# Strassen products for part of the FFN output projections of a two-layer decoder step

## What was changed

Inner tiles 8 to 15 of output tiles 2 to 7 are computed, for each pair of output tiles, as a 2x2x2 Strassen product in Winograd's form: output pair x inner fours x token halves. Seven products of 4 x 3 matmuls stand in for eight. Tiles 0 and 1 stay as they were. The sums of the tokens (`fo_tokens`, four groups of four sums, each split into high and low parts) are formed once per layer, during tiles 0 and 1; the four sums of the weights are formed per pair, in PSUM banks `aux` 1 to 3. Bank `aux` 0 collects products that belong to several outputs, and VectorE adds it to `h` between them. The blocks of a pair are taken in another order, the second block of both tiles first, and the loops are written out. The diff, without the loads and the semaphores' counts:

```diff
+FO_ORDER = [(m, c) for m in range(2) for c in range(3)]
+for m in range(2, DT, 2):
+    FO_ORDER += [(m, 1), (m + 1, 1), (m, 0), (m, 2), (m + 1, 0), (m + 1, 2)]
+FO_T = [[0, 1, 10, 11], [12, 13, 14, 15], [2, 6, 3, 7], [4, 8, 5, 9]]
...
+        fo_t = Region("fot", x_at)("t", [P, FT - 6, 2, HALF], F32R)
+        fo_f = Region("fof", x_at)("f", [P, FT - 6, 2, HALF])
+        fo_w = Region("fow", u_at)("w", [P, 2, 2, 512], F32R)
+
+        def fo_low(j, q):
+            return fo_t[:, FO_T[j][q // 2], q % 2]
+
+        def fo_plain(j, q):
+            return fo_f[:, FO_T[j][q // 2], q % 2]
+
+        def fo_high(j, q):
+            return fo_t[:, FO_T[j][2 + q // 2], q % 2]
...
+                def fo_hi_block(n):
+                    hi(Pos(b_out + n), 128 * len(FO_K[FO_ORDER[n][1]]))
+
+                def fo_hi_tokens(j):
+                    act.wait_ge(fo_sum, fo_part_n(fo_sum, layer, 1) - 12 + 4 * j)
+                    for q in range(4):
+                        nc.scalar.activation(fo_high(j, q), fo_plain(j, q), ACT.Copy).then_inc(fo_hi, 1)
+
+                def fo_square(m):
+                    act.wait_ge(h_ok, n_h0 + 8 + m + 1)
+                    if g_next is None:
+                        return
+                    if m == 0:
+                        nc.scalar.activation(ssq[:], h[:, 0, :], ACT.Square).then_inc(sq_done, 1)
+                    else:
+                        act.wait_ge(ssq_done, s_base + 8 + m)
+                        nc.scalar.activation(sq[:], h[:, m, :], ACT.Square).then_inc(sq_done, 1)
+
+                fo_hi_tokens(0)
+                fo_hi_block(3)
+                fo_square(0)
+                fo_hi_block(4)
+                fo_hi_tokens(1)
+                fo_hi_block(5)
+                fo_hi_tokens(2)
+                fo_hi_tokens(3)
+                for p in range(1, DT // 2):
+                    n, got = 6 * p, fo_part_n(fo_sum, layer, p)
+                    fo_hi_block(n)
+                    act.wait_ge(fo_sum, got + 2)
+                    nc.scalar.activation(fo_w[:, 0, 0], aux[:, 1], ACT.Copy).then_inc(fo_hi, 1)
+                    act.wait_ge(fo_sum, got + 3)
+                    nc.scalar.activation(fo_w[:, 1, 0], aux[:, 2], ACT.Copy).then_inc(fo_hi, 1)
+                    fo_square(2 * p - 1)
+                    pos = Pos(b_out + n + 1)
+                    act.wait_ge(block_done, b_out + n)
+                    act.wait_ge(w_in[pos.slot], 16 * pos.lap + 16)
+                    nc.scalar.activation(w_hi[:, 1, 512:1024], w_raw[:, pos.slot, 512:1024], ACT.Copy).then_inc(hi_done, 1)
+                    act.wait_ge(fo_sum, got + 4)
+                    nc.scalar.activation(w_hi[:, 1, 0:512], aux[:, 1], ACT.Copy).then_inc(fo_hi, 1)
+                    act.wait_ge(fo_ps, fo_ps_n(layer, p) + 2)
+                    nc.scalar.activation(fo_w[:, 0, 0], aux[:, 3], ACT.Copy).then_inc(fo_hi, 1)
+                    fo_hi_block(n + 2)
+                    fo_hi_block(n + 3)
+                    if g_next is not None and p == DT // 2 - 1:
+                        for m in range(DT - 2):
                             gain_hi(xh, m, g_next)
-                body(0, False)
-                body(1, g_next is None)
+                    fo_hi_block(n + 4)
+                    fo_square(2 * p)
+                    if g_next is not None and p == DT // 2 - 1:
+                        gain_hi(xh, DT - 2, g_next)
+                    fo_hi_block(n + 5)
...
+                def fo_tokens(j):
+
+                    got = fo_part_n(fo_sum, layer, 1) - 16 + 4 * j
+                    b1, b2 = halves(gx[:, 2 + j]), halves(gx[:, 6 + j])
+                    dve.wait_ge(gh_ok, FT * (layer + 1))
+                    dve.wait_ge(glo_ok, FT * (layer + 1))
+                    t1, t2, t3, t4 = [fo_plain(j, q) for q in range(4)]
+                    dve.wait_ge(fo_sum, got)
+                    nc.vector.tensor_tensor(t1, b1[:, 1], b1[:, 0], ALU.subtract).then_inc(fo_sum, 1)
+                    nc.vector.tensor_tensor(t3, b2[:, 1], b1[:, 1], ALU.subtract).then_inc(fo_sum, 1)
+                    dve.wait_ge(fo_sum, got + 1)
+                    nc.vector.tensor_tensor(t2, b2[:, 1], t1, ALU.subtract).then_inc(fo_sum, 1)
+                    dve.wait_ge(fo_sum, got + 3)
+                    nc.vector.tensor_tensor(t4, b2[:, 0], t2, ALU.subtract).then_inc(fo_sum, 1)
+                    for q in range(4):
+                        dve.wait_ge(fo_hi, fo_part_n(fo_hi, layer, 1) - 15 + 4 * j + q)
+                        nc.vector.tensor_tensor(fo_low(j, q), fo_plain(j, q), fo_high(j, q).bitcast(F32), ALU.subtract)\
+                            .then_inc(fo_lo, 1)
+
+                fo_tokens(0)
+                fo_lo_block(3)
+                fo_add(0)
+                fo_lo_block(4)
+                fo_tokens(1)
+                fo_lo_block(5)
+                fo_tokens(2)
+                fo_tokens(3)
+                for p in range(1, DT // 2):
+                    n, m0, m1 = 6 * p, 2 * p, 2 * p + 1
+                    got, high, read, ps = fo_part_n(fo_sum, layer, p), fo_part_n(fo_hi, layer, p), fo_read_n(layer, p), fo_ps_n(layer, p)
+                    w0, w1 = Pos(b_out + n), Pos(b_out + n + 1)
+                    r0, r1 = w_raw[:, w0.slot], w_raw[:, w1.slot]
+                    c22 = acc[:, (t_out + m1) % 2, 1]
+
+                    def part_lo(q, to, bank, up):
+                        dve.wait_ge(fo_hi, high + q)
+                        nc.vector.tensor_tensor(to, bank, up.bitcast(F32), ALU.subtract).then_inc(fo_lo, 1)
+
+                    fo_lo_block(n)
+                    dve.wait_ge(w_in[w1.slot], 16 * w1.lap + 16)
+                    dve.wait_ge(fo_lo, fo_part_n(fo_lo, layer, p))
+                    nc.vector.tensor_tensor(aux[:, 1], r1[:, 0:512], r1[:, 512:1024], ALU.add).then_inc(fo_sum, 1)
+                    dve.wait_ge(fo_sum, got + 1)
+                    nc.vector.tensor_tensor(aux[:, 2], aux[:, 1], r0[:, 0:512], ALU.subtract).then_inc(fo_sum, 1)
+                    dve.wait_ge(fo_sum, got + 2)
+                    nc.vector.tensor_tensor(aux[:, 3], r0[:, 512:1024], aux[:, 2], ALU.subtract).then_inc(fo_sum, 1)
+                    part_lo(1, fo_w[:, 0, 1], aux[:, 1], fo_w[:, 0, 0])
+                    dve.wait_ge(fo_lo, fo_part_n(fo_lo, layer, p) + 1)
+                    nc.vector.tensor_tensor(aux[:, 1], r0[:, 0:512], r1[:, 0:512], ALU.subtract).then_inc(fo_sum, 1)
+                    part_lo(2, fo_w[:, 1, 1], aux[:, 2], fo_w[:, 1, 0])
+                    if p > 1:
+                        dve.wait_ge(fo_read, read)
+                    fo_add(2 * p - 1)
+                    dve.wait_ge(fo_sum, got + 4)
+                    dve.wait_ge(hi_done, w1.b + 1)
+                    nc.vector.tensor_tensor(w_lo[:, 1, 512:1024], r1[:, 512:1024], w_hi[:, 1, 512:1024].bitcast(F32), ALU.subtract)\
+                        .then_inc(lo_done, 1)
+                    dve.wait_ge(fo_ps, ps + 1)
+                    read_add(m0, 0, aux[:, 0]).then_inc(fo_read, 1)
+                    part_lo(3, w_lo[:, 1, 0:512], aux[:, 1], w_hi[:, 1, 0:512])
+                    dve.wait_ge(fo_ps, ps + 2)
+                    read_add(m0, 1, c22).then_inc(fo_read, 1)
+                    dve.wait_ge(fo_ps, ps + 3)
+                    dve.wait_ge(fo_read, read + 2)
+                    read_add(m0, 1, aux[:, 0]).then_inc(fo_read, 1)
+                    part_lo(4, fo_w[:, 0, 1], aux[:, 3], fo_w[:, 0, 0])
+                    fo_lo_block(n + 2)
+                    dve.wait_ge(block_done, b_out + n + 2)
+                    read_add(m1, 0, aux[:, 0])
+                    read_add(m1, 1, aux[:, 0]).then_inc(fo_read, 1)
+                    fo_lo_block(n + 3)
+                    if p == DT // 2 - 1:
+                        for m in range(DT - 2):
+                            fo_x_lo(m)
+                    fo_lo_block(n + 4)
+                    dve.wait_ge(fo_read, read + 4)
+                    fo_add(m0)
+                    if p == DT // 2 - 1:
+                        fo_x_lo(DT - 2)
+                    fo_lo_block(n + 5)
+                if g_next is not None:
+                    lo(Pos(b_out + 24))
+                fo_add(DT - 1)
+                fo_x_lo(DT - 1)
...
-                with pe.Fori(0, 2) as i:
-                    for m in range(4):
-                        for c, kts in enumerate(FO_K):
-                            gemm(Pos(b_out + 3 * m + c, i, 12), t_out + 4 * i + m, (t_out + m) % 2, kts, goh, gol,
-                                 first=(c == 0), last=(c == 2), wait_x=(glo_ok, FT * layer) if m == 0 else None)
+                def fo_block(n, first, last):
+                    m, c = FO_ORDER[n]
+                    gemm(Pos(b_out + n), t_out + m, (t_out + m) % 2, FO_K[c], goh, gol, first=first, last=last, joins=m > 1,
+                         wait_x=(glo_ok, FT * layer) if m == 0 else None)
+
+                def fo_product(dst, wh, wl, xs, add):
+
```

(86 more changed lines are left out.)

## The computation

```python
D_MODEL = 1024; DEPTH = 2
D_FF = ((8 * D_MODEL // 3 + 127) // 128) * 128      # 2816 = 22 x 128

def conv_ffn(h, conv_prev, w_in, conv_w, conv_b, w_out):
    T = h.shape[1]
    u, gate = jnp.split(h @ w_in, 2, axis=-1)
    ext = jnp.concatenate([conv_prev.astype(u.dtype), u], axis=1)
    a = conv_b + sum(ext[:, j:j + T] * conv_w[j] for j in range(CONV_W))
    out = (jax.nn.silu(a) * gate) @ w_out
    return out, ext[:, -(CONV_W - 1):]

# in each layer: h = h + conv_ffn(rmsnorm(h), ...)
```

## Baseline

| | us |
|---|---|
| median of 3 runs | 1566.71 (1566.13 to 1567.67) |
| the profiled execution, its time | 1566.23 |
| its span | 1564.7 |
| TensorE matmuls busy | 1532.6 (98%) |
| VectorE busy | 953.8 (61%) |
| ScalarE busy | 748.6 (48%) |
| granted TensorE clock, mean | 0.997 |

### Profiler output for the unedited kernel

How to read it: one execution, slowest core, us unless ns; L and a number is a source line. 1 busy time by engine, 2 the same in 40 slices (tenths; PEclk the granted TensorE clock), 3 DMA queues, 4 the chain that set the end, 5 groups by cost and what they waited for, 6 DMA issues and landing times. The chain is left out here.

```text
span 1564.7 us, 36647 instructions
## 1 busy us (share of the span) xinstructions
PE 1532.6 (98%) x13694; PEld 1454.8 (93%) x13694; DVE 953.8 (61%) x1700; ACT 748.6 (48%) x1283; POOL 459.5 (29%) x495
## 2 busy tenths in 40 slices
PE   7999999999999999999999999999999999999997
PEld 7999999989999999999999999655899999999997
DVE  6667666656977676633354444678449867676221
ACT  6444444435466666522344455666444656565110
POOL 1222222214475655010010100222135765551000
PEclk9999999999999999999999999999999999999999
DMA  6222322213233232222333434599422323232330
GB/s 214 69 87 86 91 86 77 77 55 116 68 109 108 80 107 83 78 84 84 94 120 117 129 96 148 195 349 347 145 76 81 108 81 107 81 103 88 97 103 25
DMA packets 52883, 174.14 MB, mean 111 GB/s; under 512 B 7266, under 2 KB 9330, under 8 KB 52770
## 3 DMA queue, kind: packets, MB, share of 16 engines
q1 hardware_dynamic: 47858, 155.46, 30.7%
q0 software_dynamic: 4912, 17.12, 3.0%
HBM read 159.99 MB, written 12.57 MB: 110 GB/s over the span
## 5 line engine op out<-in xcount | busy, mean ns | idle before, releaser
L534 ACT ACTIVATE w_hi<-w_raw 128x1024 fp32r<-128x1024 f32 (+1 forms) x143 | 146.9, 1027 | 302.2 <-PE acc L2046 266.8
L1037 DVE TENSOR_TENSOR w_lo<-w_raw,w_hi 128x1024 fp32r<-128x1024 f32 (+1 forms) x141 | 171.9, 1219 | 144.0 <-ACT w_hi L534 142.3
L2046 PE MATMUL acc<-xl,w_hi 128*128 128x288 f32 x1008 | 227.7, 307 | 7.9 <-DVE xl L1049 7.4
L2046 PE MATMUL acc<-xh,w_hi 128*128 128x288 f32 x1008 | 216.3, 296 | 0.0
L2046 PE MATMUL acc<-xh,w_lo 128*128 128x288 f32 x1008 | 216.1, 296 | 0.0
L2046 PEld LDWEIGHTS acc<-xl,w_hi 128*128 128x128 f32 x1008 | 162.1, 190 | 16.6 <-issue 13.9
L2238 PE MATMUL aux<-ffn_xsh,w_lo 128*128 128x288 f32 x576 | 169.9, 295 | 0.0
L2238 PE MATMUL aux<-ffn_xsh,w_hi 128*128 128x288 f32 x576 | 169.7, 295 | 0.0
L2238 PE MATMUL aux<-ffn_xsl,w_hi 128*128 128x288 f32 x576 | 169.4, 294 | 0.2
L2046 PEld LDWEIGHTS acc<-xh,w_hi 128*128 128x128 f32 x1008 | 162.7, 189 | 0.0
L2046 PEld LDWEIGHTS acc<-xh,w_lo 128*128 128x128 f32 x1008 | 162.4, 189 | 0.0
(11 more groups left out here) (341 smaller groups left out, 3435.3 us busy)
## 6 DMA issues: line engine op xcount, KB each, us to landing
w_raw<-w_fi_in SPq DMA_DIRECT2D x88, 512.0 KB, 3.8
w_raw<-w_fo_in SPq DMA_DIRECT2D x32, 512.0 KB, 3.6
att_Vd<-cache_v_in SPq DMA_DIRECT2D x32, 512.0 KB, 5.6
w_raw<-w_mix_in SPq DMA_DIRECT2D x31, 512.0 KB, 3.7
w_raw<-w_kv_in SPq DMA_DIRECT2D x16, 512.0 KB, 3.7
w_raw<-w_qg_in SPq DMA_DIRECT2D x16, 512.0 KB, 3.6
dec_Kd<-cache_k_in SPq DMA_DIRECT2D x16, 512.0 KB, 6.6
w_raw<-cache_k_in SPq DMA_DIRECT2D x16, 512.0 KB, 7.4
```

Source lines behind the costliest of these rows:

```text
L534: nc.scalar.activation((w_hi[:, pos.slot % SPL] if dst is None else dst)[:, 0:width], w_raw[:, pos.slot, 0:width] if raw is None else raw[ ...
L1037: nc.vector.tensor_tensor(low[:, 0:width], w_raw[:, pos.slot, 0:width] if raw is None else raw[:], high[:, 0:width].bitcast(F32), ALU.subt ...
L2046: mm = nc.tensor.matmul(dst[:, hf, 0:HALF], W[:, 128 * (j0 + j):128 * (j0 + j) + 128], x[:, HALF * hf:HALF * hf + HALF], start=(first and ...
```

## A guess before measuring

TensorE was taken to set the output projection's time. A 9.4 us saving against 11.9 us of waits gave about +2.5 us net, 1569.2 us; range 1561.5 to 1575, chances 0.24 faster, 0.38 same, 0.38 slower.

## Timing with the edit

About level: a run takes 0.42% more time than it did.

The change makes the kernel slower: 1573.61 us in the median of five runs (1572.79 to 1574.17) against 1566.55 (1565.83 to 1567.67) in the same session, a ratio of 1.0042 with a 95% interval of 1.0031 to 1.0053.

What follows compares the result with a forecast made beforehand.

Steps and rivals of the forecast that it cites:

- wait for tile 1's first block: Output projection, each layer: the block comes behind four token sums, ready near 650.4 us, about 2.9 us lost.
- release of tile 1's accumulator: First pair's third product waits for the addition behind four weight sums and two low parts: about 1.6 us lost a layer.
- The saving: Output projection: 12 fewer matmuls a pair, 72 over three pairs and two layers, at 0.131 us, worth 9.4 us.
- The slack: Before tile 1's first weight block: low part ends at 646.2 us, tile 0 at about 647.5, so 1.3 us.
- The sum of the waits: TensorE's waits in both layers' output projections: 2 x (2.9 + 0.3 + 1.6) + 2.3 = 11.9 us.
- Tile 2's first block: Output projection, each layer: the other three groups of token sums leave this block roughly 0.3 us late.
- The reads of the shared accumulator: First read comes after tile 1's freeing addition, in layer 0 also a ScalarE square: 2.1 us layer 0, 0.2 layer 1.
- The way to a slower end: Token-sum handoffs cost another 0.1 us each; tile 2's first block and accumulator's release some 2.5 us later a layer: 1574 us.

## Afterwards

### Why the time came out above the forecast

The prediction was 1569.2 us, 0.2% above the kernel before, between 1561.5 and 1575; the time was 1573.61 us, slower by 0.42%. The main cause of the slowdown is the token sums. They stand on VectorE and ScalarE ahead of a weight block that had 1.5 us to spare. With them left out (the products then read raw gate products, so the output is another one), the kernel took 1561.69 us, 0.38% less than the kernel before; with them, it takes 0.42% more. The difference of 11.9 us is about the sum of three terms below: the wait for tile 1's first block (2 x 2.9), the lower clock behind it (3.0) and the late release of tile 1's accumulator (2 x 1.4).

- **The saving** (72 matmuls at 0.131 us, 9.4 us) was right. Without the token sums, layer 1's projection took 134.92 us for 1020 matmuls against 139.48 for 1056.
- **The wait for tile 1's first block**, put at 2.9 us a layer because its split comes behind the first four token sums, was right: 2.9 us in both layers. (The slack was 1.5 us where it was reckoned as 1.3.)
- **The sum of the waits left out what follows the first of them. This is the step that failed.** TensorE came back from that wait at a granted clock of 0.51 in layer 0 and 0.52 in layer 1 and ran 12 and 14 matmuls at about 0.24 us, not 0.132: 1.4 and 1.6 us lost. With 20 matmuls of no use in the wait's place the slow stretch was gone and the kernel took 1570.99 us. The Trainium skill, page "TensorE: Matmul & The Clock Gate", section "What's actually happening", says that the clock is set by how busy TensorE has been of late, with 1.2 GHz when idle. The trace agrees with that (0.51 and 0.52 behind the wait, 1.00 before it).
- **Tile 2's first block**, forecast 0.3 us late, was not late: its low part ended at 669.72 us and TensorE went on at 669.80. TensorE itself came later to tile 2, by what it had lost at tile 1. With tile 1's block split ahead of the token sums, tile 2's first block was late by 2.0 us in layer 0 and 1.4 in layer 1, and the kernel took 1568.46 us: the sums' work does not fit under two tiles, and a change of order only moves part of the wait.
- **The release of tile 1's accumulator**, for which the third product of the first pair waits (put at 1.6 us a layer), was about right, 1.4. It too belongs to the token sums, since without them the weight sums came early enough and the wait was gone.
- **The reads of the shared accumulator**, for which the fourth product waits (put at 2.1 us in layer 0), were a term of the right mechanism and too small: 3.85 us. The square on ScalarE was counted, but not the addition on GpSimd that it starts: beside it the low part of half a weight block, which stands ahead of the read on VectorE, took 1.50 us and not 0.69. With the square moved back the kernel took 1569.99 us. The Trainium skill, page "SBUF — State Buffer", section "Who interferes with whom", says that a VectorE instruction with two inputs in SBUF contends with a GpSimd instruction that reads SBUF. The trace agrees with that (1.50 us beside GpSimd's addition, 0.69 in layer 1 without one).
- **The way to a slower end** that was named, 1574 us by slower handoffs in the token sums, has the right time by luck: it was to come through tile 2's first block and the release of tile 1's accumulator, and neither was later than forecast. The first block of tile 1, behind four of these sums, was ready when it was reckoned to be.

In sum the waits were put at 11.9 us and were 15.9 (9.6 in layer 0, 6.3 in layer 1); of the 4.0 between, 3.0 are the clock and 1.9 the slowed reads (3.85 - 2.1 in layer 0, 0.35 - 0.2 in layer 1), less 0.9 for the two terms that came out smaller.

What stays open: the part ahead of the first projection took 0.4 us longer, and the cause of that was not tried. In the profiles of the four variants, which have the same code there, it ended between 630.30 and 630.62 us, so most of the 0.4 can be scatter between executions. Not tried either are the two changes of order together (tile 1's block first, and the square moved back); from their separate gains, 1568.46 us less 3.5 in layer 0, an estimate is 1565 us.

### What to carry to other kernels

Before matmuls are traded for sums on other engines, look up the slack of the next operand that those engines must deliver at that place: here a block had 1.5 us, four sums with their splits took 3.8 us, and a saving of 9.5 us became a loss of 7. Add to each wait of a full TensorE what its clock may lose behind it, and remember that moving the sums helps only where the engine has the time for all of them before the next deadline. A small operation can cost more than its length: the square ahead of half a block put two engines and a slowed subtraction into TensorE's path.

### What the runs showed of the hardware

- The clock behind a wait of a busy TensorE: after idle times of 2.73 us (both layers) and of 2.0 us (with tile 1's block split first) it stood at 0.50 to 0.52 in the next stretch; after 1.28, 1.39 and 1.4 us it stayed at 1.00. Matmuls with no use for their result kept it up.
- A VectorE subtraction of two SBUF operands beside a GpSimd addition of 1.43 us was longer by 0.8 us (512 columns, 0.69 to 1.50) and by 1.0 us (1024 columns, 1.22 to 2.22). The two overlapped for 0.95 and 1.14 us, so the subtraction all but stood still until the addition ended. With 768 columns it was the same: 0.75 us of overlap, 0.96 to 1.56 us. The addition took 1.42 to 1.44 us each time.
